# Seven of eight pieces of the output weights kept on chip from tile 1 on, with a gather ring of 13 slots

## The edit

From tile 1 on, pieces 3 to 6 of the output weights are also kept. They are loaded once, in tile 1, into four rows of arena that were slots of the gather ring, so the ring has 13 slots. Tile 0 streams five pieces of the output weights as before, tiles 1 to 4 stream one each. The ring of five in lev starts with piece 7 and the first four query pieces in tiles 1 to 4.

```diff
-RING = 17
+RING = 13
+WO_LATER = 4
+W_ROWS = 3 * DC + 1
...
-        arena = sb("arena", [P, (RING + DC) * D])
+        arena = sb("arena", [P, W_ROWS * D])
...
-        ring = [arena[:, n * D:(n + 1) * D] for n in [DC + RING - 1, *range(LATER), *range(2 * DC, 3 * DC), *range(LATER, DC)]]
+        ring = [arena[:, n * D:(n + 1) * D] for n in [3 * DC, *range(LATER), *range(2 * DC, 2 * DC + LATER), *range(LATER, DC)]]
+        w_out_later = arena[:, (2 * DC + LATER) * D:3 * DC * D].rearrange("p (r n) -> p r n", r=WO_LATER)
...
+        def first_streamed(t):
+
+            return WO_KEPT + (WO_LATER if t else 0)
+
+        def streamed_before(t, slot):
+
+            return sum(1 for i in range(t) for c in range(first_streamed(i), 2 * DC) if c % WO_RING == slot)
...
+                if t == 1:
+
+                    sp.wait_ge(item_done, 1 + LATER_ITEMS.index((G_HI, LATER - 1)) + 1)
+                    sp.dma_start(w_out_later[:, :, :], w_out[0, WO_KEPT * P:(WO_KEPT + WO_LATER) * P, :].rearrange(
+                        "(c p) n -> p c n", p=P)).then_inc(wo_later_in, 16)
                 sp.wait_ge(at_ready, HG * (t + 1))
...
-                for c in range(WO_KEPT, WO_KEPT + WO_RING):
+                for c in range(first_streamed(t), first_streamed(t) + WO_RING):
                     load_w_out(c)
...
-                for c in range(WO_KEPT + WO_RING, DC + WO_RING):
+                for c in range(first_streamed(t) + WO_RING, DC + WO_RING):
                     sp.wait_ge(wo_used, 2 * DC * t + c - WO_RING + 1)
                     load_w_out(c)
...
-                    in_slot = [i for i in range(WO_KEPT, 2 * DC) if i % WO_RING == slot]
-                    weights = w_out_kept[:, c, :] if c < WO_KEPT else w_out_sb[:, slot, :]
-                    if c >= WO_KEPT:
-                        pe.wait_ge(wo_in[slot], 16 * (len(in_slot) * t + in_slot.index(c) + 1))
+                    in_slot = [i for i in range(first_streamed(t), 2 * DC) if i % WO_RING == slot]
+                    if c < WO_KEPT:
+                        weights = w_out_kept[:, c, :]
+                    elif c < first_streamed(t):
+                        weights = w_out_later[:, c - WO_KEPT, :]
+                    else:
+                        weights = w_out_sb[:, slot, :]
+                    if c >= first_streamed(t):
+                        pe.wait_ge(wo_in[slot], 16 * (streamed_before(t, slot) + in_slot.index(c) + 1))
                     elif t == 0 and c == 0:
                         pe.wait_ge(wo_kept_in, 16)
+                    elif t == 1 and c == WO_KEPT:
+                        pe.wait_ge(wo_later_in, 16)
```

More of the change, by code:

```diff
@@ L272, in build @@
         wo_in = [sem(f"wo_in{i}") for i in range(WO_RING)]
+        wo_later_in = sem("wo_later_in")
         v_meta_in, later_fg_done, later_fg_evac = sem("v_meta_in"), sem("later_fg_done"), sem("later_fg_evac")
```

## What the kernel has to compute

```python
def trunk_layer(x, ...):
    h = rms_norm(x, norm1_gain)
    q, k, v, logf, hq, hk, hlogf, hi, hg = mixer_projections(h, w_in, b_forget, lower_bound)
    ...  # forgetting attention and the HGRN2 recurrence
    mix = jnp.concatenate([att, hgrn_output(o, hg, hg_norm_gain, x.dtype)], axis=-1)
    x = x + jnp.einsum('btm,md->btd', mix, w_out)          # w_out: 1024 x 1024
    h2 = rms_norm(x, norm2_gain)
    x = x + peer_ffn(h2, peer_w_query, peer_sub_keys, peer_expert_u, peer_expert_v)

def block(xb):                                             # of peer_ffn
    q = (xb @ w_query).reshape(T, PEER_HEADS, 2, PEER_HALF)  # w_query: 1024 x 2048
    ...  # top 16 of 16 x 16 key pairs per head: eidx has 128 experts a token
    act = gelu(jnp.einsum('thkd,td->thk', expert_u[eidx], xb))
    return jnp.einsum('thk,thkd->td', gate * act, expert_v[eidx])
```

## Where the time went without the edit

| what | value |
|---|---|
| median of 3 runs | 2008.51 us |
| profiled execution: its time, its span | 2017.13 us, 2015.0 us |
| PE, DVE, POOL, ACT busy | 59%, 63%, 58%, 17% |
| moved by DMA | 719.92 MB |
| gathers of expert_u and expert_v | 576 and 576 |

### Its profile

One profiled execution on the slowest core, in us unless ns is written; L12 is line 12 of the kernel. 1 busy time (PEld: TensorE's weight loads), 2 busy tenths in 40 slices (PEclk: granted clock), 3 DMA queues, 4 the chain that ended last, 5 costly groups with the idle time before them and its releaser, 6 DMA issues.

```text
span 2015.0 us, 15599 instructions
## 1 busy us (share of the span) xinstructions
PE 1183.9 (59%) x4888; PEld 507.5 (25%) x4888; DVE 1264.8 (63%) x2795; ACT 339.7 (17%) x1014; POOL 1169.1 (58%) x1192
## 2 busy tenths in 40 slices
PE   7999997679623586434456743465585222223565
PEld 4444543444112332112223311132341000000111
DVE  5554548875899787666638876656688455654100
ACT  2223011212102003111211211112122000002111
POOL 3013014425677655777675577757657677777673
PEclk9999898889955887766777886767887555557766
DMA  9525647879899999999999999999999999999998
GB/s 348 151 78 184 226 156 284 283 289 393 305 410 409 409 411 410 375 409 409 351 394 411 410 409 409 409 388 360 410 411 389 410 410 409 409 409 410 412 409 321
DMA packets 208017, 719.92 MB, mean 357 GB/s; under 512 B 23248, under 2 KB 26816, under 8 KB 206784
## 3 DMA queue, kind: packets, MB, share of 16 engines
q0 software_dynamic: 168528, 613.52, 77.7%
q1 hardware_dynamic: 39408, 105.42, 14.5%
HBM read 702.61 MB, written 15.70 MB: 356 GB/s over the span
## 4 chain that ended last, share of the span: by engine, by line
DMA 31%; PE 21%; DVE 19%; POOL 12%; issue 6%; ACT 2%; POOLq 0%; DVEq 0%; ACTq 0%
DMA arena<-peer_expert_v,idx_v 21%; DMA arena<-peer_expert_u,idx_all 10%; DVE arena L1481 9%; POOL arena L661 8%; PE PD L1130 5%; POOL arena L655 4%; PE PB L1320 3%; PE PA L1320 2%; PE PB L1347 2%; PE PD L1107 2%; PE PA L1130 1%; PE PB L1202 1%; DVE w L1619 1%; PE PA L1266 1%; DVE w L1616 1%
## 5 line engine op out<-in xcount | busy, mean ns | idle before, releaser
L1481 DVE SCALAR_TENSOR_TENSOR arena<-arena,PC 128x1024 f32<-128x1024 f32 x576 | 680.1, 1218 | 170.4 <-DMA arena<-peer_expert_u,idx_all 162.3
L655 POOL DMA_INDIRECT arena<-peer_expert_u,idx_all x576 | 544.1, 945 | 358.4 <-DVE arena L1481 150.9
L661 POOL DMA_INDIRECT arena<-peer_expert_v,idx_v x576 | 573.3, 995 | 251.0 <-issue 142.6
L1130 PE MATMUL PD<-arena,diag_v 128*32 128x512 f32 x1792 | 363.7, 886 | 535.3 <-DMA arena<-peer_expert_v,idx_v 512.2
L1130 PEld LDWEIGHTS PD<-arena,diag_v 128*32 128x32 f32 x1792 | 80.8, 142 | 777.4 <-issue 777.2
L889 ACT ACTIVATE diag_v<-consts,gate_all 128x32 f32<-128x32 f32 x576 | 137.4, 309 | 584.8 <-PE PD L1130 455.7
L1107 PE MATMUL PD<-arena 128*128 128x512 f32 x384 | 185.1, 632 | 1.5 <-ACT arena L861 1.5
L1130 PE MATMUL PA<-arena,diag_v 128*32 128x512 f32 x512 | 95.5, 882 | 70.8 <-DMA arena<-peer_expert_v,idx_v 70.8
L1107 PEld LDWEIGHTS PD<-arena 128*128 128x128 f32 x384 | 74.4, 202 | 84.5 <-issue 81.2
L1202 PE MATMUL PB<-v_pr,w 128*128 128x64 f32 (+1 forms) x224 | 50.8, 370 | 67.7 <-ACT w L950 67.7
L1544 DVE TENSOR_TENSOR PA<-PA,consts 128x128 f32<-128x128 f32 (+4 forms) x56 | 14.0, 250 | 118.6 <-PE PA L1183 118.4
(11 more groups left out here) (265 smaller groups left out, 1412.7 us busy)
## 6 DMA issues: line engine op xcount, KB each, us to landing
arena<-w_in SPq DMA_DIRECT2D x14, 2048.0 KB, 13.8
lev<-peer_w_query SPq DMA_DIRECT2D x40, 512.0 KB, 8.8
lev<-w_out SPq DMA_DIRECT2D x25, 512.0 KB, 9.8
arena<-peer_expert_u,idx_all POOLq DMA_INDIRECT x576, 10.1
arena<-peer_expert_v,idx_v POOLq DMA_INDIRECT x576, 12.8
act<-staged SPq DMA_DIRECT2D x4, 1796.0 KB, 8.6
act<-sub_keys_t SPq DMA_DIRECT2D x5, 1024.0 KB, 18.1
staged<-arena POOLq DMA_DIRECT2D x4, 1024.0 KB, 6.7
```

The costliest lines, as they stand in the source:

```text
L655: pool.indirect_dma_start(slot, None, peer_expert_u[0], bass.IndirectOffsetOnAxis(ap=idx_all[:, k:k + 1], axis=0)).then_inc(arrived, 16)
L661: pool.indirect_dma_start(slot, None, peer_expert_v[0], bass.IndirectOffsetOnAxis(ap=idx_v[:, k:k + 1], axis=0)).then_inc(arrived, 16)
L1130: ins = pe.matmul(psum[c * STRIP:(c + 1) * STRIP, half * 512:(half + 1) * 512], diag_v[:, at * STRIP:(at + 1) * STRIP], ring[slot_of[v_pla ...
L1481: eng.scalar_tensor_tensor(out=slot, in0=slot, scalar=1.0, in1=h2_dots[:, :], op0=ALU.mult, op1=ALU.mult, accum_out=out).then_inc(free, 1)
```

## Measured

New time over old: 1.0136, so slower.

The changed kernel takes 2034.55 us (median of 4 runs, 2033.21 to 2035.92) against 2008.61 us before (2001.33 to 2009.1). The ratio is 1.0136 with a 95% interval of 1.0117 to 1.0156, so 23.5 to 31.3 us were lost. The profiled execution took 2033.8 us.

A forecast was written before the change was run, and what follows sets the result against it. The prediction took the DMA engines at 410 GB/s to bound the kernel, falling short only where consumers stop freeing slots. It summed 2008.5 + 10.2 (levels) + 1 (projection stage) to about 2020 us, 8 times in 10 between 1997 and 2037 us.

The forecast's parts named there:

- The saved loads bring nothing: Projection stage, tiles 1 to 4: 12 fewer 512 KB loads, 15.3 us of transfer, leave a PE-paced stage; saving taken as used up.
- The levels stages cost 5.1 us each: Levels of tiles 3 and 4: four slots fewer start the DMA hole 5.1 us earlier, not made good; 10.2 us together.
- The hole at the top-k costs 1 us in all: Projection stage, read from tile 3: engines run dry before PE frees a slot; saving used up, 1 us lost in all.
- the dots end up to 5 us earlier: Tile 3, loads gone: dots end up to 5 us earlier, while the ring holds 5.1 us less of gathers.
- the last dots of tile 3 end at 1118.6 us: Tile 3's projection stage before the change: last dots end at 1118.6 us, then the ring fills with value gathers.
- The pause of GpSimd behind it: Tile 3, after the dots: GpSimd issues one gather in 1130 to 1140 us, as PE takes values only after query scores.
- The head stages do not slow by themselves: Head stages: 13 slots hold 16.6 us of gathers, an estimate, which should be enough; no loss counted.

## Looking back

### Why the prediction was right in its direction and too small

The main cause of the measured outcome is the ring's four lost slots: the kernel before with 13 slots and nothing else changed took 2034.34 us, the changed kernel 2034.55 us, and the kernel before 2006.85 to 2008.61 us. The prediction named that cause and a slower kernel, at 2020 us with a range of 1997 to 2037 us. The time lies in the range, but the loss was put at 11 us and is 26 us. The term that was mis-sized is the one for the top-k stages: 1 us in all, where the stretches behind them grew by 11.0 us.

**The saved loads bring nothing: right.** The prediction took the 12 streamed loads fewer, 15.3 us of transfer, as used up, because they leave a stage that compute paces. With 16 such loads left out and the ring at 17 slots the kernel took 2005.55 us against 2006.85 (ratio 1.0003, 0.9981 to 1.0024). The stage from the transposes of the mixed rows to the chosen indices takes 119.6 to 120.9 us in tiles 3 and 4 in every trace, with the loads or without. In it the gathers can only run ahead until the ring is full: 72 are issued, with the loads or without.

**The levels stages cost 5.1 us each: right in mechanism, a little small.** The prediction had the hole in the levels of tiles 3 and 4 start four gathers earlier, 10.2 us in all. From the start of the levels to the output projection, the two traces with 17 slots (the kernel before, and the one with the loads out) have 87.2 and 82.8 us in tile 3, mean 85.0, and 82.8 and 83.4 in tile 4, mean 83.1. The two with 13 slots (the changed kernel, and the ring alone) have 90.3 and 90.3, and 90.9 and 89.9. That is 5.3 and 7.3 us, 12.6 in all where 10.2 stood. Part of it is a second hole at the grams of tile 4, 332 and 355 GB/s, where the engines moved 409 before.

**The hole at the top-k costs 1 us in all: this is the step that failed.** The prediction looked at tile 3 alone. It had the dots end up to 5 us earlier with the loads gone and set that against the 5.1 us by which the ring holds less. Its pieces came true: the last dots of tiles 3 and 4 end 58.3 to 59.5 us after the start of the output projection in the two traces with all loads in the queue (17 slots and 13) and 53.5 to 54.8 us in the two without them; and the engines did run dry. But the balance drawn from them is wrong. Earlier dots shorten nothing, since the stage ends with the chosen indices, and the lost lead is work that is still to be done when it ends. At the copy of the indices of tiles 2, 3 and 4 GpSimd had issued 308, 564 and 820 gathers with 17 slots, the loads in or out, and 304, 560 and 816 with 13. So the two don't cancel, and from 17 slots to 13, without any added wait, the stretches behind the three top-k stages grew by 4.5, 1.9 and 4.6 us (worked out below), 11.0 us where 1 us stood. A run that cuts the lead alone points the same way: with 17 slots and the lead cut to 13 gathers only from the output stage to the top-k, the kernel took 2023.52 us against 2009.98 (ratio 1.0088, 1.0054 to 1.0121). That loss holds a part of what the added waits cost, 6 to 10 us when they stand on every gather, so by itself it would not settle the point.

One line was also misread. The prediction had the last dots of tile 3 end at 1118.6 us. That is where the chain of waits leaves them; eight more follow, and the last one is this, ending at 1128.8 us:

```profile
1127.56 1.22 DVE L1481 SCALAR_TENSOR_TENSOR arena<-arena,PC 128x1024 f32<-128x1024 f32 x1
```

The pause of GpSimd behind it is as the prediction said, since it was read from the windows.

**What was left out is the head start.** At the end of a stage that compute paces, the gathers stand as far ahead as the ring has slots; with four slots fewer, four gathers of 1.28 us are left over for the stage that follows. If the gathers set the pace there, the 5.1 us show. After the last top-k nothing but gathers is left: that stretch takes 459.0 and 459.3 us with 17 slots and 463.6 and 463.8 us with 13, which is 4.6 us. The heads of tile 3, after tile 2's top-k, grew by 4.5 us (mean of 157.6 and 155.0 to that of 160.7 and 160.8), those of tile 4 by 1.9 us (160.5 to 162.4), less than the two traces of either ring differ among themselves. With the two levels stages and 1.1 us in the stages between, that makes 24.7 us; the spans of the same four traces differ by 23.9 us (2007.6 to 2031.5, tiles 0 to 2 and rounding being the rest). As a rule of thumb: three passages after a top-k and two at the levels, 5 x 5.1 = 25.6 us. With 15 slots the rule gives 5 x 2 x 1.28 = 12.8 us, and the kernel took 2020.28 us, 13.4 us above 2006.85.

The single passages scatter around 5.1 us, from 1.9 to 7.3 us; the count of five is a summary that two ring sizes bear out, not an exact law. Tile 2 loses nothing that shows, as its end comes at 825.7 us before and 824.0 us after: why its own passages are free isn't shown.

**The head stages do not slow by themselves: right.** The prediction held 13 slots, 16.6 us of gathers, to be enough there. With the lead cut to 13 in the heads and the levels, the heads of tile 3 took 157.4 us, as with 17 slots, and the end 459.0 us.

**The rows that told it.** GpSimd's windows and the chain give two paces. A gather is issued every 0.94 + 0.30 = 1.24 us and moved in 1.28 us (512 KB at 410 GB/s), so neither has speed in hand to make a late gather good. Yet not every hole costs time: with the loads left out and 17 slots the engines moved 370 to 379 GB/s in the middle of tile 4's top-k, and the kernel was no slower. The Trainium skill, "DMA: Bandwidth & Descriptors", section "Anatomy of one DMA — SWDGE (gpsimd) path", states about 2.0 us plus bytes/436 GB/s for one DMA from GpSimd; worked out from it, an estimate, a 512 KB gather lands 3.2 us after its issue when nothing is ahead of it. In this case's trace of before the quickest gather landed 4.2 us after its issue began, of which the issuing instruction takes 0.94 us; so the two agree if one counts from that instruction's end, and not from its start. The medians fell from 10.1 us (expert_u) and 12.8 us (expert_v) with 17 slots to 8.5 us for both after the change, which is the queue in front of a gather getting shorter.

### What to carry to other kernels

This kernel alternates between stages paced by compute and stages paced by transfers. A slot of its prefetch ring is worth up to one transfer at a passage from the one kind to the other; here two rings fit five such passages. Count them, and the stretch after the last of them too, before giving slots away. Bytes taken out of a stage that compute paces were worth nothing, even though the DMA engines looked full there (407 to 411 GB/s), because the ring was what stopped the gathers. Ask of each saved transfer whether something could run further ahead in its place.

### What the runs showed of the hardware that was not expected

GpSimd's gathers are not all issued at one pace. Late in tile 4's top-k four of them took twice as long and more, beside large VectorE operations. Two of the four, after the change (instructions in order of time, one engine each):

```profile
1549.05 0.94 POOL L678 DMA_INDIRECT arena<-peer_expert_v,idx_v  x1 [0.30 <-issue]
1550.30 2.49 POOL L678 DMA_INDIRECT arena<-peer_expert_v,idx_v  x1 [0.30 <-issue]
1553.10 2.02 POOL L678 DMA_INDIRECT arena<-peer_expert_v,idx_v  x1 [0.30 <-issue]
1555.42 0.94 POOL L678 DMA_INDIRECT arena<-peer_expert_v,idx_v  x1 [0.30 <-issue]
```

```profile
1549.43 0.23 DVE L1738 CAST lev<-lev 128x128 f32<-128x128 uint32 x1
1549.69 2.29 DVE L1741 TENSOR_TENSOR w<-lev,consts 128x2048 f32<-128x2048 f32 x1
1552.02 2.29 DVE L1743 TENSOR_TENSOR w<-w,lev 128x2048 f32<-128x2048 f32 x1
1554.34 2.29 DVE L1744 TENSOR_REDUCE lev<-w 128x128 f32<-128x2048 f32 x1
```

Each slow issue ends 0.81 us after a TENSOR_TENSOR ends (1552.79 against 1551.98, 1555.12 against 1554.31), and the one that starts at 1555.42, beside a TENSOR_REDUCE that takes as long, has the usual 0.94 us. The kernel before has the same four in that stage, of 2.49, 2.02, 2.15 and 2.02 us, so they are no part of the loss. An issue of 2.02 to 2.49 us is slower than the 1.28 us in which a gather is moved, so in that stretch the engines live on the lead: 362 and 288 GB/s in 1550 to 1570 us after the change, 403 and 325 in 1540 to 1560 before it. The Trainium skill, "SBUF — State Buffer", section "Who interferes with whom", states that a VectorE instruction with two inputs in SBUF contends with a GpSimd instruction that reads SBUF, and that tensor_reduce never contends on this chip. The trace agrees on both, as the TENSOR_TENSOR operations have two inputs in SBUF; that the gather's reading of its indices is what waits was not tried by any run here.

The jitter was a surprise too: the kernel with 17 slots spread from 1996.49 to 2011.54 us in 13 runs, those with 13 slots from 2031.25 to 2035.92 us in two sets of 4. Why is open.
